# A long fused program on one core: the batch order of a stick-breaking attention, and a projection that waits for its input by blocks

## The diff under test

The plan hands out the ring's buffers with the scores two batches ahead of the weights' transposes. PE makes the scores of batch 1 between the two halves of the projection of v, and those of batch b+1 in round b. ACT makes copies, exp(-|z|) and logarithms of batches 0 and 1 before round 1, each followed by the copy of a half of v; in round b it makes the exponentials of batch b-1 first, then all of the logarithm work of batch b+1, then copies out the heads of batch b-2 and the transposed weights of batch b-1. DVE runs the chain unit after unit, and behind unit i masks the weights of unit i-4. In the recurrent layer, the output projection waits for block k ahead of its k-th product, instead of for all eight ahead of the first.

```diff
--- before.py
+++ after.py
@@ -300,13 +300,12 @@
     for it in a.wv:
         it.release = ("wide", a.v + 1)
     a.gz, a.gw = {}, {}
-    for b in range(2 * H2 // BATCH + 1):
-        for k in range(BATCH):
-            if b * BATCH < 2 * H2:
-                a.gz[b * BATCH + k] = ring.take()
-        for k in range(BATCH):
-            if b:
-                a.gw[(b - 1) * BATCH + k] = ring.take()
+    batches = 2 * H2 // BATCH
+    for b in range(batches + 1):
+        for i in range(b * BATCH + (BATCH if b else 0), min(b + 2, batches) * BATCH):
+            a.gz[i] = ring.take()
+        for i in range(max(b - 1, 0) * BATCH, b * BATCH):
+            a.gw[i] = ring.take()
     a.o = wide.take(H2)
     a.wo = [item("attn_out", 0, i, 4096) for i in range(2)]
     a.out = wide.take(2)
@@ -904,10 +903,12 @@
                 for it in s.wo:
                     arrived(it)
 
-                def rows_out(its, g, src, t):
+                def rows_out(its, g, src, t, heads=None):
                     wclaim(g)
                     for h in range(2):
                         for k in range(DC):
+                            if heads and h == 0:
+                                pe.wait_ge(heads, k + 1)
                             a = (k % 4) * D + h * 512
                             last = mm(wbank(g)[:, h * 512:(h + 1) * 512], src[:, k, t * P:(t + 1) * P],
                                       W(its[k // 4])[:, a:a + 512], start=(k == 0), stop=(k == DC - 1))
@@ -1052,8 +1053,10 @@
             for i in range(5, 8):
                 column_group(r.w[i // 2], i % 2, r.proj[i])
 
-            pe.wait_ge(lru_h, DC)
-            rows(r.wo, r.out, xb)
+            for it in r.wo:
+                arrived(it)
+            rows_out(r.wo, r.out, xb, 0, lru_h)
+            rows_out(r.wo, r.out + 1, xb, 1)
 
             def down(f, i, t):
                 for h in range(2):
@@ -1117,13 +1120,17 @@
                 taken(pe, a.q + g)
 
             stick_scores(0)
-            rows(a.wv, a.v, xT)
+            for it in a.wv:
+                arrived(it)
+            rows_out(a.wv, a.v, xT, 0)
+            stick_scores(1)
+            rows_out(a.wv, a.v + 1, xT, 1)
             wtaken(pe, a.v)
             wtaken(pe, a.v + 1)
-            for b in range(NB + 1):
-                if b:
-                    stick_scores(b)
-                before = range(max(b - 1, 0) * BATCH, b * BATCH)
+            for b in range(1, NB + 1):
+                if b + 1 < NB:
+                    stick_scores(b + 1)
+                before = range((b - 1) * BATCH, b * BATCH)
                 for j in before:
                     g = a.gw[j]
                     pe.wait_ge(z_w, j + 1)
@@ -1453,10 +1460,9 @@
             def step(i):
                 return i % (3 * BATCH), i % (2 * BATCH), (i % 2 + 1) * P
 
-            for b in range(NB + 2):
-                these = range(b * BATCH, min(b + 1, NB) * BATCH)
-                before = range(max(b - 1, 0) * BATCH, min(b, NB) * BATCH)
-                v = {}
+            def logs(b):
+
+                these, v = range(b * BATCH, (b + 1) * BATCH), {}
                 for i in these:
                     s3, s2_, kk = step(i)
                     g = a.gz[i]
@@ -1474,31 +1480,39 @@
                     _, s2_, kk = step(i)
                     taken(act, a.gz[i])
                     v[i] = did(A(zl[:, s2_, 0:kk], zl[:, s2_, 0:kk], ACT.Exp, scale=-1.0))
-                if b >= 2:
-
-                    for h in range((b - 2) * BATCH // 2, (b - 1) * BATCH // 2):
-                        g = a.o + h
-                        wfilled(act, g)
-                        A(o2T[:, h, :], wbank(g)[:, 0:SEQ], ACT.Copy).then_inc(wide_free[g % WIDE], 1)
+                for i in these:
+                    _, s2_, kk = step(i)
+                    need(v[i])
+                    A(zl[:, s2_, 0:kk], zl[:, s2_, 0:kk], ACT.Ln, bias=1.0).then_inc(z_ln, 1)
+
+            def head_rows(b):
+                for h in range(b * BATCH // 2, (b + 1) * BATCH // 2):
+                    g = a.o + h
+                    wfilled(act, g)
+                    A(o2T[:, h, :], wbank(g)[:, 0:SEQ], ACT.Copy).then_inc(wide_free[g % WIDE], 1)
+
+            for t in range(2):
+                logs(t)
+                g = a.v + t
+                wfilled(act, g)
+                A(v2[:, t, :], wbank(g)[:, :], ACT.Copy).then_inc(wide_free[g % WIDE], 1)
+            for b in range(1, NB + 1):
+                before = range((b - 1) * BATCH, b * BATCH)
                 for j in before:
                     s3, _, kk = step(j)
                     act.wait_ge(z_arg, j + 1)
                     A(zs[:, s3, 0:kk], zs[:, s3, 0:kk], ACT.Exp).then_inc(z_out, 1)
-                for i in these:
-                    _, s2_, kk = step(i)
-                    need(v[i])
-                    A(zl[:, s2_, 0:kk], zl[:, s2_, 0:kk], ACT.Ln, bias=1.0).then_inc(z_ln, 1)
-                if b == 0:
-                    for t in range(2):
-                        g = a.v + t
-                        wfilled(act, g)
-                        A(v2[:, t, :], wbank(g)[:, :], ACT.Copy).then_inc(wide_free[g % WIDE], 1)
+                if b + 1 < NB:
+                    logs(b + 1)
+                if b >= 2:
+                    head_rows(b - 2)
                 for j in before:
                     g, kk = a.gw[j], (j % 2 + 1) * P
                     filled(act, g)
                     if j >= BATCH:
                         o_wait(act, a, j - BATCH)
                     A(wT[:, j % BATCH, 0:kk], bank(g)[:, 0:kk], ACT.Copy).then_inc(ring_free[g % RING], 1)
+            head_rows(NB - 1)
             layer_norm(2)
             ffn(pl.ffn[1])
             layer_norm(3)
@@ -2155,25 +2169,29 @@
             v1 = did(V.memset(one_row, 1.0))
             need(v1)
             NB = 2 * H2 // BATCH
-            for b in range(NB + 1):
-                for j in range(max(b - 1, 0) * BATCH, b * BATCH):
-                    kk = (j % 2 + 1) * P
-                    w_ = zs[:, j % (3 * BATCH), kk - P:kk]
-                    dve.wait_ge(z_out, j + 1)
-                    V.tensor_tensor(w_, w_, K("tri"), ALU.mult).then_inc(z_w, 1)
-                for i in range(b * BATCH, min(b + 1, NB) * BATCH):
-                    kk = (i % 2 + 1) * P
-                    zi, sp_, cum = zs[:, i % (3 * BATCH), 0:kk], zl[:, i % (2 * BATCH), 0:kk], zcum[:, i % 2, 0:kk]
-                    dve.wait_ge(z_ln, i + 1)
-
-                    need(did(V.scalar_tensor_tensor(sp_, zi, 0.0, sp_, ALU.max, ALU.add)))
-                    need(did(V.tensor_tensor(sp_[:, kk - P:kk], sp_[:, kk - P:kk], K("tri"), ALU.mult)))
-
-                    need(did(V.tensor_tensor_scan(cum[:, ::-1], one_row[:, 0:kk], sp_[:, ::-1], 0.0,
-                                                  ALU.mult, ALU.add)))
-
-                    need(did(V.tensor_tensor(zi, zi, cum, ALU.subtract)))
-                    V.tensor_scalar(zi, zi, 0.0, None, ALU.min).then_inc(z_arg, 1)
+            def weights_below(j):
+                kk = (j % 2 + 1) * P
+                w_ = zs[:, j % (3 * BATCH), kk - P:kk]
+                dve.wait_ge(z_out, j + 1)
+                V.tensor_tensor(w_, w_, K("tri"), ALU.mult).then_inc(z_w, 1)
+
+            for i in range(NB * BATCH):
+                kk = (i % 2 + 1) * P
+                zi, sp_, cum = zs[:, i % (3 * BATCH), 0:kk], zl[:, i % (2 * BATCH), 0:kk], zcum[:, i % 2, 0:kk]
+                dve.wait_ge(z_ln, i + 1)
+
+                need(did(V.scalar_tensor_tensor(sp_, zi, 0.0, sp_, ALU.max, ALU.add)))
+                need(did(V.tensor_tensor(sp_[:, kk - P:kk], sp_[:, kk - P:kk], K("tri"), ALU.mult)))
+
+                need(did(V.tensor_tensor_scan(cum[:, ::-1], one_row[:, 0:kk], sp_[:, ::-1], 0.0,
+                                              ALU.mult, ALU.add)))
+
+                need(did(V.tensor_tensor(zi, zi, cum, ALU.subtract)))
+                V.tensor_scalar(zi, zi, 0.0, None, ALU.min).then_inc(z_arg, 1)
+                if i >= BATCH:
+                    weights_below(i - BATCH)
+            for j in range((NB - 1) * BATCH, NB * BATCH):
+                weights_below(j)
             layer_norm(2, a.out, False)
             ffn(pl.ffn[1])
             layer_norm(3, pl.ffn[1].down, False)
```

## The computation

```python
def rg_lru_block(x, ...):                     # layer 0 of the second block, 256 positions, width 1024
    ...
    _, h = lax.associative_scan(_lin_combine, (a, u), axis=1)
    return (h.astype(x.dtype) * y_br) @ w_out + b_out

def stick_breaking_attention(q, k, v):        # layer 1, 8 heads of 128, blocks of 128 queries
    for i in range(S // Q_BLOCK):
        ...
        z = jnp.einsum('bqhd,bkhd->bhqk', q_blk, k_p).astype(jnp.float32) * scale
        mask = k_pos[None, :] < q_pos[:, None]
        log_beta = jax.nn.log_sigmoid(z)
        log_1m = jnp.where(mask, jax.nn.log_sigmoid(-z), 0.0)
        suffix = lax.cumsum(log_1m, axis=3, reverse=True) - log_1m
        w = jnp.where(mask, jnp.exp(log_beta + suffix), 0.0)
        o = jnp.einsum('bhqk,bkhd->bqhd', w, v_p.astype(jnp.float32))
        ...

for layer in range(2):
    mix = rg_lru_block(x, ...)  or  stick_breaking_attention(q, k_sh, v_sh) @ attn_w_out[j]
    x = layer_norm(DN_ALPHA * x + mix, ...)
    x = layer_norm(DN_ALPHA * x + conv_ffn(x, ...), ...)
```

## Where the time went without the edit

| | |
|---|---|
| time, median of 3 | 3708.31 us (3708.05 to 3710.08) |
| the profiled execution | 3709.0 us, its span 3707.2 us |
| mean granted PE clock, share of full speed | 0.974 |
| PE busy | 3072.7 us (83%) |
| DVE busy | 2106.4 us (57%) |
| ACT busy | 995.6 us (27%) |
| POOL busy | 1063.8 us (29%) |
| recurrent output projection starts | 2968.53 us |
| stick attention, scores of batch 0 to the start of its output projection | 3331.12 to 3406.72 us |

### Profiler output for the unedited kernel

How to read it: one execution, slowest core, us unless ns; L and a number is a source line. 1 busy time by engine, 2 the same in 40 slices (tenths; PEclk the granted TensorE clock), 3 DMA queues, 4 the chain that set the end, 5 groups by cost and what they waited for, 6 DMA issues and landing times. The chain is left out here.

```text
span 3707.2 us, 34544 instructions
## 1 busy us (share of the span) xinstructions
PE 3072.7 (83%) x9132; PEld 1639.6 (44%) x9132; DVE 2106.4 (57%) x4951; ACT 995.6 (27%) x2925; POOL 1063.8 (29%) x820
## 2 busy tenths in 40 slices
PE   7789999777777777777778997777777889987998
PEld 5454444232332322232245863223322657774676
DVE  5887824677667767677647126776665432214223
ACT  2240012333333333333323112433332300014100
POOL 0000001555555555555520004555555000000000
PEclk9899999999999999999998999999999999997999
DMA  6125524999999999999951339999999424441343
GB/s 254 68 91 204 216 83 176 421 422 422 421 421 422 422 421 422 422 420 421 422 233 46 114 121 387 421 422 422 421 422 422 180 104 153 152 156 42 136 153 114
DMA packets 133022, 1037.41 MB, mean 280 GB/s; under 512 B 14768, under 2 KB 14896, under 8 KB 16304
## 3 DMA queue, kind: packets, MB, share of 16 engines
q0 software_dynamic: 110592, 805.36, 52.3%
q1 hardware_dynamic: 22320, 230.70, 16.5%
HBM read 1034.95 MB, written 1.05 MB: 279 GB/s over the span
## 5 line engine op out<-in xcount | busy, mean ns | idle before, releaser
L984 PE MATMUL wide<-arena 128*128 128x512 f32 x2304 | 1076.1, 611 | 349.0 <-ACT arena L1360 348.9
L1530 POOL DMA_INDIRECT arena<-in_uv_tab,arena x576 | 782.9, 1359 | 644.5 <-PE wide L984 550.9
L2017 DVE CUSTOM_DVE_ANT_0 arena<-arena,xn 128x1024 f32<-128x1024 f32 x576 | 704.4, 1225 | 383.7 <-DMA arena<-in_uv_tab,arena 370.6
L984 PEld LDWEIGHTS wide<-arena 128*128 128x128 f32 x2304 | 418.6, 191 | 978.2 <-ACT arena L1360 555.6
L984 PE MATMUL wide<-hT_b,arena 128*128 128x512 f32 x768 | 359.5, 611 | 119.8 <-ACT arena L1360 119.8
L1351 ACT ACTIVATE arena<-arena 128x2 f32<-128x2 f32 x384 | 78.7, 205 | 1219.7 <-DVE arena L2017 1219.7
L1077 PE MATMUL ring<-hT_b,wbuf 128*128 128x256 f32 x1536 | 343.0, 382 | 2.4 <-ACT hT_b L1374 2.4
L1530 POOL DMA_INDIRECT hT_b<-in_uv_tab,arena x192 | 258.7, 1347 | 229.4 <-PE wide L984 181.4
L1077 PEld LDWEIGHTS ring<-hT_b,wbuf 128*128 128x128 f32 x1536 | 294.7, 192 | 61.8 <-issue 23.2
L2017 DVE CUSTOM_DVE_ANT_0 hT_b<-hT_b,xn 128x1024 f32<-128x1024 f32 x192 | 235.0, 1224 | 149.4 <-DMA hT_b<-in_uv_tab,arena 149.4
L1520 POOL COPY arena<-arena 128x16 uint32 (+1 forms) x48 | 22.0, 459 | 938.0 <-DVE arena L1978 937.7
(11 more groups left out here) (267 smaller groups left out, 3030.6 us busy)
## 6 DMA issues: line engine op xcount, KB each, us to landing
wbuf<-in_w_ffn SPq DMA_DIRECT2D x48, 1536.0 KB, 6.3
wbuf<-in_w_mod_rows SPq DMA_DIRECT2D x44, 1024.0 KB, 5.0
wbuf<-in_w_m SPq DMA_DIRECT2D x16, 2048.0 KB, 8.4
arena<-in_uv_tab,arena POOLq DMA_INDIRECT x576, 12.5
wbuf<-in_w_out SPq DMA_DIRECT2D x4, 2048.0 KB, 7.5
wbuf<-in_w_query SPq DMA_DIRECT2D x4, 2048.0 KB, 7.5
wbuf<-in_lru_in SPq DMA_DIRECT2D x4, 2048.0 KB, 11.5
wbuf<-in_w_a SPq DMA_DIRECT2D x4, 1344.0 KB, 12.0
```

What stands on the lines that cost most here:

```text
L984: last = mm(wbank(g)[:, h * 512:(h + 1) * 512], dg[:, k % SLOTS, :], uv[k % SLOTS][:, D + h * 512:D + (h + 1) * 512], start=False, stop=False,
L1530: nc.gpsimd.indirect_dma_start(uv[k % SLOTS], None, w["uv_tab"], bass.IndirectOffsetOnAxis(ap=ixf[:, par, k:k + 1], axis=0))\
L2017: V.tensor_tensor_reduce(u, u, xn[:, t, :], 1.0, 0.0, ALU.mult, ALU.add, dots[:, par, k:k + 1]).then_inc(dot_done, 1)
```

## On the chip

Change in run time: -0.58%.

The changed kernel takes 3685.51 us (median of 4, 3685.15 to 3686.28) against 3708.24 us before in the same comparison (3708.05 to 3710.08): ratio 0.9942, 95% interval 0.993 to 0.9955, 22.7 us less. The profiled executions have spans of 3707.2 and 3683.8 us, 23.4 us apart.

The account below looks back on a forecast made before the run. The prediction took serial handovers among PE, DVE and ACT to hold the program's end. Recurrent projection (5.2 to 7.5 us) and stick attention (7.7 us) summed to 15 us: 3693 us, range 3688 to 3700.

Parts of the forecast that it names:

- only moves ahead: PE's long projections and feed-forward after stick attention: predicted to start earlier, with no time of their own gained.
- no gain: Attention's output projection: the clock was taken as low before and after, so nothing was counted there.
- Recurrent projection, predicted 5.2 to 7.5 us: Recurrent output projection waiting block by block: 5.2 us of idle time go, about 2.3 more if the clock stays up.
- DVE's head start covers its slower pace: Recurrent output projection: PE needs a block every 0.86 us, DVE makes one every 1.06; 2.2 us head start, hardly any wait.
- whether the clock stays at full speed without the gap: Recurrent output projection: if so, 33 matmuls need 14.3 us instead of 16.8, put at about 2.3 us more gained.
- Stick attention, predicted 7.7 us: Logarithms one batch ahead shorten the rounds; the next projection starts at about 3399 us instead of 3406.72.
- the pace of the new rounds, 9.5 us: Stick attention: ACT, the longer of the two engines, sets rounds of about 9.5 to 10 us instead of 12.81.
- The first mask was put at 3364.5 us: Stick attention: DVE's first mask predicted at about 3364.5 us, against 3366.45 before.
- 8 us behind its third round: Stick attention: a tail of 8 us after three rounds of 9.5 from 3362.8, before the next projection.
- the strongest risk: Stick attention: mask stalls and full banks cost 3 to 4 us in each of four rounds, 3716 us; slower 0.02.
- The stall that the prediction feared: Stick attention: DVE's interleaved masks stall its chain on ACT; part of the 3 to 4 us per round case.
- Its other fear: Stick attention: two-ahead scores fill all four banks, transposes wait for ACT's copies; part of the 3 to 4 us case.

## Looking back

### Why the time came out below the forecast range

The prediction gave 3693 us (3688 to 3700) for a kernel of 3708.3; the changed kernel measured 3685.5, 22.7 us less than before and not 15. It added up two gains: PE no longer waits for the last block ahead of the recurrent output projection, and ACT's work becomes the length of a round of stick attention. Both are borne out. What failed was the step behind them, that all else keeps its time: "only moves ahead", and "no gain" from the clock in the attention's output projection.

**Main cause of the measured outcome.** Two things of nearly equal size. PE no longer waits 5.29 us for the last of eight gated blocks ahead of the recurrent output projection, and the clock stays up in it: wait and projection take 27.5 us instead of 35.4 (34.7 in another execution of before). And the logarithms of stick attention are made one batch ahead, which takes its full rounds from 12.8 and 12.2 us to 9.6 and 9.9, 5.5 of the 8.9 us by which the stage fell from 75.6 to 66.7. Another 2.3 us lie ahead of the first exponentials, since scores and logarithms of the second batch now run within the projection of v, and 1.1 behind the last full round. The first alone brought the kernel from 3706.7 to 3696.0 us, the second alone to 3696.8. Of the 23.4 us between the first two profiles these two stages are 16.8; 5.2 lie ahead of the change, in code that it leaves alone.

**Recurrent projection, predicted 5.2 to 7.5 us: 7.9 us measured in the stage.** The argument that DVE's head start covers its slower pace held without a single wait: PE needs a block each 0.86 us, DVE makes one each 1.06 us, and the third was done within 0.1 us of PE's start. The part that the prediction held open, whether the clock stays at full speed without the gap, came out for it: with the gap, 64 matmuls took 29.4 to 30.3 us in four traces; without it 27.6 in four. The term was a little small by its own figures, too: 16.8 less 14.3 us for the first 33 matmuls is 2.5 and not 2.3. Kernel before, the first 4.8 us behind the gap and the 12 us after them:

```profile
2968.53:2973.30 4.77, 4.77 (x6) 2.18 (x7) 0.00 (x0) 0.00 (x0) 0.00 (x0) 0.50 0.00 0
2973.30:2985.30 12.00, 12.00 (x29) 5.27 (x28) 0.29 (x1) 0.00 (x0) 0.00 (x0) 1.00 0.00 0
```

The granted clock (third number from the end) is at the half level first and then at the full one. The Trainium skill, in "TensorE: Matmul & The Clock Gate", section "Part 1: The HAM clock gate", describes a clock that is either 1.2 or 2.4 GHz and falls back to the lower level when PE has idled. With that the traces agree: 0.86 is the mean of the two levels over the first 16.8 us after the gap, and without a gap the clock stayed at 1.00.

**Stick attention, predicted 7.7 us: 8.9 us.** ACT's work was read as the pace of the new rounds, 9.5 us; the two full ones are 9.63 and 9.86 us, with ACT busy 8.55 and 9.22 us in them. The third took 8.21 us, with DVE busier than ACT. The first mask was put at 3364.5 us on the old time axis; it came at 3349.69, 14.5 us earlier because the stage starts at 3316.65 and no longer at 3331.12, which makes 3364.2. With 2.5 us of extra copies in a round, ACT made the rounds 1.8 and 2.5 us longer, so it does set the pace of the second; in the first, part of the copies fell into its 1.03 us of idle time. The missing 1.2 us lie in the tail for the most part: from the last exponentials to the projection it is 6.3 us, and the prediction put 8 us behind its third round.

**The masks between the units: named by the prediction as the strongest risk, and worth nothing by themselves.** The changed kernel with the masks back in front of each batch's chain took 3684.9 us against 3685.5, and its attention 65.6 us against 66.7. Put alone into the kernel before they cost 20.6 us (3726.6 against 3706.0): there each mask, and with it PE's transposes, ACT's copies and the next batch's scores, stood behind a unit of the chain, and no logarithms were ready to fill the time. The stall that the prediction feared exists, then, but with the logarithms ahead it shrinks to 1.25 and 1.47 us of idle DVE in a round, beside which ACT works on. Its other fear, that the scores two batches ahead fill all four banks and hold up the transposes, came true once, for 1.26 us, and not in the later rounds:

```profile
3350.94 0.30 PE L695 MATMUL ring<-const,xn 128*128 128x128 f32 x1 [1.26 <-ACT arena L1477]
```

**The step that failed: nothing else was given any time.** Three terms were left out or set at zero. The first is the largest and the one that took the time out of the range: without it the difference would have been about 18 us and the time about 3690, inside it.
- Ahead of the change, 5.2 us between the two first profiles, in code that is the same. This is not of the change's making so far as the runs show: two traces of the kernel before differ by 3.3 us at that place and by up to 6.0 us ahead of it, and eight traces whose instructions are alike up to there lie between 2957.7 and 2963.2 us. About half of the 5.2 us arise in one stretch near 135 us, where the clock was granted at 0.72 in the kernel before and at 1.00 after, and as much there lies between the two traces of the kernel before. So as far as shown this term is chance, and not an effect that a closer reading of the change would have given. The four first timings of before (3708.1 to 3710.1) also lay on the high side of its later ones (3703.7 to 3712.4, median 3706.7). By that median the change is worth 21.2 us. Whether the 2958.0 and 2957.7 of the two fastest traces are the low end of the same spread, or have a cause of their own, stays open; the four timings of the changed kernel lie within 1.1 us of each other.
- The attention's output projection, "the clock there is low before and after, no gain": 29.3 us before, 27.5 after. In two traces (29.3 and 29.2 us), both of the kernel before, a stretch of half clock reached into its first microseconds, as in the first of them:

```profile
3406.72:3410.20 3.48, 3.48 (x4) 1.48 (x5) 0.00 (x0) 0.84 (x1) 0.00 (x0) 0.50 0.00 0
3410.20:3436.00 25.80, 25.80 (x62) 11.35 (x61) 5.36 (x7) 0.29 (x1) 0.00 (x0) 1.00 0.00 1
```

In the six others it had ended ahead of the projection, and two of these have the old order of the scores and logarithms: with the recurrent projection by blocks alone, and the attention as before, it took 27.5 us. So the 1.7 us come with where that stretch ends, and not with the new rounds as such; whether it ends late in the kernel before by chance or for a reason stays open. The same section of the Trainium skill says that the points at which the clock is reconsidered are not tied to the start of a kernel, so that the same kernel varies from run to run. The traces agree: behind the same gap of 5.29 us the 64 matmuls of the recurrent projection took 30.1 us in one trace of the kernel before and 29.4 in the other.
- The feed-forward behind the recurrent projection, 1.3 us: 330.8 to 331.2 us in the four traces without the gap, 332.0 to 332.7 in the four with it. It starts after the layer norm while the clock is low, and the low stretch ended earlier in it; in its first 10 us the clock was granted at 0.71 to 0.75 in the traces with the gap and at 0.81 to 0.83 in those without. Against this the last stage was 1.7 us longer in the profile after (272.9 us against 271.2), with 0.69 in the first 10 us of its feed-forward.

Without the 5.2 us ahead, the difference of the profiles is 18.2 us. The change's own two stages bring 16.8 of it, against the 15 (15.2 by its terms) of the prediction; the other 1.4, to rounding, are what other stages gained and lost, and the granted clock differs in each of them.

### What to carry to other kernels

Where two engines hand a batch back and forth, add up each one's work in a round and compare with the round: 9.3 and 8.1 us in 12.8 said that both were waiting, and that making one engine's input a batch ahead would bring the round down to the busier one's work. Move the input ahead first: interleaving the consumer's small steps without that put each of them behind a step of the next batch and cost 20 us here. And when a change removes an idle gap ahead of long matmuls, add the clock: removing 5.3 us of waiting was worth 7.2 to 8.1, by the trace that it is compared with.

A range for a difference of 15 us in a program of 3.7 ms has to hold the spread of everything else, too: single executions of one kernel here lay up to 9 us apart, and three timings that agree within 2 us did not show it.

### What the runs showed of the hardware

The same instruction stream got different clocks in different executions. In two traces of the unchanged kernel a stretch of 12 us near 135 us ran 17 matmuls at 0.72 in one and 37 at 1.00 in the other, with a wait of 3.47 us on PE in the one and of 0.92 in the other, and the second gained 2.6 us there. Near 2895 us it was the second whose clock was at half, and it lost 2.7 us. Such differences add up with either sign: the second trace was up to 6.0 us ahead, 3.3 at the first stage of the change, and 4.7 at the end.

ACT loads a table twice in every full round, once for the exponentials and once for the logarithms. Timeline of ACT after, the same switches in the first batch, ahead of the rounds:

```profile
3318.70 0.43 ACT L1477 ACTIVATE arena<-ring 128x256 f32<-128x256 f32 x1
3319.15 1.28 ACT L1482 ACT_TABLE_LOAD   x1
3320.44 1.12 ACT L1482 ACTIVATE arena<-arena 128x128 f32<-128x128 f32 x4
3321.58 1.28 ACT L1486 ACT_TABLE_LOAD   x1
3322.88 1.12 ACT L1486 ACTIVATE arena<-arena 128x128 f32<-128x128 f32 x4
```

A load takes 1.28 us, and the whole switch 1.31 us, from the end of the work before it (3319.13) to the next activation (3320.44). In the second full round it is 1.31 us for both as well (loads at 3363.69 and 3367.54, next activations at 3364.98 and 3368.84); two of them are 2.6 of the 9.2 us that set the pace of a round. The Trainium skill, in "ScalarE: Activation LUTs", section "What ACT_TABLE_LOAD costs", gives 1283 ns for a load, which the rows bear out, and another 1380 ns of drain for each switch, which they do not: here the measured 1.31 us decides. A kernel without the switches wasn't tried.
